# A causal mask moved to the scores of an attention, and planes of their own for the last expert's down weights

## The chip, the cores and the metric

The kernel runs on one core of a Trainium2 chip. The metric is the device time of one execution in microseconds (us). Five engines with queues of their own share the work: TensorE (PE; its weight loads are shown as PEld), VectorE (DVE), ScalarE (ACT), GpSimd (POOL) and SyncE (SP), which issues most of the transfers. They wait for each other through semaphores.

## What is computed

One inference step of a layer over 1024 prompt rows and 64 sample rows of 1024 numbers: an attention and a recurrent branch are merged, projected and normalised; then 64 experts, of which each row takes eight, and a last norm. The change touches two places of it. The first is the stick-breaking attention, eight heads of 128 columns:

```python
z = jnp.einsum('bqhd,bkhd->bhqk', q, k).astype(F32) / math.sqrt(SB_HEAD_DIM)
mask = k_pos[None, :] < q_pos[:, None]
log_keep = jnp.where(mask, jax.nn.log_sigmoid(-z), 0.0)
after = lax.cumsum(log_keep, axis=3, reverse=True) - log_keep
log_w = jnp.where(mask, jax.nn.log_sigmoid(z) + after, 0.0)
w = jnp.where(mask, jnp.exp(log_w), 0.0)
return jnp.einsum('bhqk,bkhd->bqhd', w.astype(v.dtype), v)
```

With softplus(z) = max(z, 0) + ln(1 + exp(-|z|)), log_keep is -softplus(z), and w is exp(z - C), where C is the sum of softplus over the keys from s to the query's own. The second place is the down projection of an expert:

```python
hb = jax.nn.silu(xb @ w_gate[e]) * (xb @ w_up[e])
return y.at[toks].add((hb @ w_down[e]) * ws[:, None]), None
```

## The kernel before

**Phases.** A mixer (`mixer`, some 1400 us) does the input projection, the attention and the recurrent branch (hgrn) head by head. A bridge follows (output projection, norm, routing, shared expert), then the experts (`experts`, from about 1668 us on), then the last norm (`last_norm`). Between phases all engines meet at a barrier. In each phase every engine has a program of its own, written out in order; semaphores tie them.

**The attention of a head.** Keys are on partitions, queries on columns. `attention_units` lists 14 units per head: for the upper half of the queries keys 7 to 0 (units 0 to 7, of which 0 to 3 touch the diagonal, with 128, 256, 384 and 512 columns), for the lower half keys 3 to 0 (units 8 to 11, all on the diagonal, with the same widths), and for the 64 sample rows unit 12 (64 keys and 64 columns, on the diagonal) and unit 13 (the cached keys). On the diagonal, the mask falls into the first 128 columns of a unit. A unit passes through these steps:

- PE, line 581: scores into one of two PSUM banks, Z. A bank is free again when the unit two before has been read out (`z_copied`).
- DVE `front`, L988: copy of the bank to `z` (five buffers), raising `z_copied`.
- ACT `front`, L782, L784, L786: absolute value, exp, ln into `l`.
- DVE `middle`, L996: l = max(z, 0) + l, the softplus. On the diagonal also L1000: the first 128 columns times `before`, which is 1 where a key comes before the query and 0 elsewhere. This raises `sp_done`.
- POOL, L1262 and L119: high and low part of l for exact products (`sph`, `spl`).
- PE `sums`, L598 and L599, then `carry`, L609 and L610: running sums over the keys, in PSUM. `carry(n)` waits for `arg_done` of unit n.
- DVE `back`, L1008: z minus the sum. On the diagonal also L1012: minimum with `cap`, which is 0 where a key counts and -1e30 elsewhere. This raises `arg_done`.
- ACT `back`, L792: exp. PE `values`, L626: times the values.

**Order around it.** In each iteration n of a head PE does scores of unit n + 3, then a piece of the input projection as filling (`fill`; lines 125 to 127, L550, L560), then `carry(n - 1)`, `sums(n)` and `values(n - 1)`. DVE does `front(n + 3)`, `middle(n + 2)`, its share of reading out the filling, `back(n)`, and beside it the gates of the recurrent branch (L1045 to L1059, 1088 columns wide or scans of 128). POOL also splits the weights of the projection (L119, 128x1024) and merges the head before (L1239 to L1248, 1088 wide). The last head has no next head to project for, so its later iterations have no filling but transposes.

**The end of the experts.** Down weights come as 128x2048 f32 numbers into `wd` (two buffers) and are split in two planes, `wdh` by ACT (`down_high`, L114) and `wdl` by DVE (`down_low`, L119). There is one pair of planes, so ACT waits for `d_done` of the expert before. PE multiplies three times (low rows by high plane, high by low, high by high; L125 to L127): twelve matmuls for an expert of at most 128 rows, which all experts from rank 50 on are. ACT scales the result by the rows' weights (`copy_rows`, L2306 and L2315), and POOL adds the rows to `ys_d` in HBM with an indirect DMA (L2214), each expert's after that of the expert before has landed. When all adds have landed, SP loads `ysum` (L2407) and the last norm runs. ACT's last rows of program are: gate and hidden of expert 63, copies of 62, `down_high(63)`, copies of 63.

## Time and profile before

| what | us |
|---|---|
| three runs | 2524.86, 2527.47, 2534.57 (median 2527.47) |
| profiled execution | 2527.42 |
| its span, first to last instruction | 2522.8 |
| TensorE busy | 2356.2 |
| VectorE busy | 1487.0 |
| ScalarE busy | 1049.8 |
| GpSimd busy | 1474.0 |
| mean granted clock of TensorE | 0.977 of full |

The span is what the trace shows; the time of the execution contains 4.6 us more around it. Busy shares of engines overlap. Where PE is busy throughout, other engines' time costs nothing; it counts where PE stands idle for them. The profile names for each idle time what ended it. The ends of matmuls are modelled, so idle times in front of matmuls are good to some tenths of a us. Lines are those of the kernel before.

### The profile page before, as it was taken

To read this page: it belongs to the slowest core of one execution; us is meant where nothing else is said; L and a number is where in the kernel's file an instruction comes from. 1 tells how busy PE (TensorE), PEld (TensorE's weight loads), DVE (VectorE), ACT (ScalarE), POOL (GpSimd) and SP (SyncE) were. 2 spreads that over 40 slices of the span, in tenths; PEclk is the share of its full clock that TensorE was granted. 3 is DMA by queue.
4 is the path that set the end of the run, shared out by engine and by line. 5 is a ranking of instruction groups with operands and counts; after the bars stand their busy time and mean duration, and the time that the engine had idled before them with its cause. 6 is when DMAs were issued, how large, how long until landed. Compare 5 with 4: busy or idle time off the path is not lost. (4 is left out here: it accounts for less than half of the span.)

```text
span 2522.8 us, 38184 instructions
## 1 busy us (share of the span) xinstructions
PE 2356.2 (93%) x14242; PEld 2121.9 (84%) x14242; DVE 1487.0 (59%) x2629; ACT 1049.8 (42%) x1731; POOL 1474.0 (58%) x1526
## 2 busy tenths in 40 slices
PE   4999999999999999999989699899999999999982
PEld 4889899898898998988969587569999999999981
DVE  7375665756757658567577689534444444455334
ACT  3352634525436245254362322123444444444334
POOL 6355574575646646656466446567666676776640
PEclk9999999999999999999999799899999999999996
DMA  5201111011011111110111432399999999999995
GB/s 175 73 27 43 39 40 58 28 36 56 28 43 48 36 56 36 34 48 31 39 38 77 159 119 84 116 238 299 322 326 328 341 343 345 342 347 355 359 346 179
DMA packets 210705, 380.64 MB, mean 151 GB/s; under 512 B 25794, under 2 KB 132670, under 8 KB 210010
## 3 DMA queue, kind: packets, MB, share of 16 engines
q1 hardware_dynamic: 180330, 302.31, 33.8%
q0 software_dynamic: 30192, 75.89, 12.6%
q8 instruction: 114, 1.87, 0.3%
q14 instruction: 69, 0.57, 0.1%
HBM read 310.78 MB, written 76.41 MB: 153 GB/s over the span
## 5 line engine op out<-in xcount | busy, mean ns | idle before, releaser
L125 PE MATMUL ps<-xTh,w_mix_low 128*128 128x368 f32 (+1 forms) x1728 | 596.7, 345 | 1.4 <-DVE xTl L119 1.4
L126 PE MATMUL ps<-xTl,w_mix_high 128*128 128x368 f32 (+1 forms) x1728 | 569.6, 330 | 0.0
L127 PE MATMUL ps<-xTh,w_mix_high 128*128 128x368 f32 (+1 forms) x1728 | 567.5, 328 | 0.0
L2202 POOL DMA_INDIRECT xg_early<-h_d,tabq_early x304 | 315.8, 1039 | 101.5 <-issue 86.3
L125 PEld LDWEIGHTS ps<-xTh,w_mix_low 128*128 128x128 f32 x1728 | 326.3, 189 | 11.1 <-issue 7.8
L126 PEld LDWEIGHTS ps<-xTl,w_mix_high 128*128 128x128 f32 x1728 | 326.6, 189 | 9.1 <-issue 6.3
L127 PEld LDWEIGHTS ps<-xTh,w_mix_high 128*128 128x128 f32 x1728 | 325.9, 189 | 0.0
L2214 POOL DMA_INDIRECT ys_d<-yo,tab_early x114 | 210.2, 1844 | 180.8 <-DMA ys_d<-yo,tab_early 91.2
L119 POOL TENSOR_TENSOR w_mix_low<-w_mix_raw,w_mix_high 128x1024 fp32r<-128x1024 f32 x72 | 175.1, 2432 | 123.7 <-ACT w_mix_high L114 88.4
L119 DVE TENSOR_TENSOR wdl<-wd_early,wdh 128x2048 fp32r<-128x2048 f32 x64 | 146.7, 2292 | 132.4 <-ACT wdh L114 82.9
L1282 POOL TENSOR_TENSOR x_m<-x_m,kh_m 128x128 f32<-128x128 f32 (+1 forms) x272 | 124.0, 456 | 144.8 <-ACT x_m L833 144.8
L2315 ACT ACTIVATE yo<-ps,wcol 128x512 f32<-128x512 f32 x228 | 156.2, 685 | 85.5 <-PE ps L127 30.9
L2243 PEld LDWEIGHTS ps<-xgT,wg_early 128*128 128x128 f32 x1376 | 181.8, 191 | 7.8 <-issue 3.3
L2243 PE MATMUL ps<-xgT,wg_early 128*128 128x144 f32 (+6 forms) x1376 | 183.6, 292 | 2.4 <-DVE xgT L2340 2.4
L2243 PE MATMUL ps<-xgT,wu_early 128*128 128x144 f32 (+6 forms) x1376 | 182.1, 291 | 0.0
L1262 POOL CAST sph_m<-l_m 128x128 fp32r<-128x128 f32 (+3 forms) x112 | 60.0, 535 | 203.4 <-PE ps L599 142.5
L2243 PEld LDWEIGHTS ps<-xgT,wu_early 128*128 128x128 f32 x1376 | 177.8, 190 | 0.0
L2351 DVE SCALAR_TENSOR_TENSOR yo<-ps,wcol,yo 16x512 f32<-16x512 f32 (+5 forms) x100 | 73.9, 739 | 144.1 <-ACT yo L2315 120.1
L1094 DVE TENSOR_TENSOR pm_m<-ps,masks 128x1024 f32<-128x1024 f32 (+1 forms) x72 | 83.2, 1155 | 112.2 <-PE ps L657 112.2
L1282 POOL TENSOR_TENSOR x_m<-x_m,hq_m 128x128 f32<-128x128 f32 (+1 forms) x272 | 140.7, 517 | 0.0
L1098 DVE TENSOR_REDUCE aT_m<-pm_m 128x128 f32<-128x1024 f32 (+1 forms) x72 | 136.6, 1897 | 2.5
L114 ACT ACTIVATE hTh<-hT 128x256 fp32r<-128x256 f32 x64 | 26.8, 418 | 265.8 <-DVE hT L2373 202.4
(366 smaller groups left out, 5024.5 us busy)
## 6 DMA issues: line engine op xcount, KB each, us to landing
wd_early<-in_w_exp_down SPq DMA_DIRECT2D x64, 1024.0 KB
wg_early<-in_w_exp_gate SPq DMA_DIRECT2D x82, 512.0 KB
wu_early<-in_w_exp_up SPq DMA_DIRECT2D x82, 512.0 KB
w_mix_raw<-in_w_in SPq DMA_DIRECT2D x72, 512.0 KB, 3.8
wg<-in_w_exp_gate SPq DMA_DIRECT2D x42, 512.0 KB
wu<-in_w_exp_up SPq DMA_DIRECT2D x42, 512.0 KB
xg_early<-h_d,tabq_early POOLq DMA_INDIRECT x316
mT_d<-gs_m SPq DMA_DIRECT2D x8, 544.0 KB, 2.7
```

What stands on the lines that cost most here:

```text
L119: return dve.tensor_tensor(lo, x, hi.bitcast(F32), ALU.subtract)
L125: pe.matmul(out, ll, rh, start=start, stop=False)
L126: pe.matmul(out, lh, rl, start=False, stop=False)
L127: return pe.matmul(out, lh, rh, start=False, stop=stop)
L1094: dve.tensor_tensor(pm[:m, j % 2, 0:s, 0:m], pp, masks[:m, 0:s, 0:m], ALU.mult).then_inc(masked, 1)
L1098: dve.tensor_reduce(aT[:m, j % 2, 0:m], pm[:m, j % 2, 0:s, 0:m].rearrange("p l t -> p t l"), AX.X, ALU.add).then_inc(a_done, 1)
L1282: pool.tensor_tensor(xs, xs, seg(q, LEVELS[i], side), ALU.mult).then_inc(x_done, 1)
L2202: pool.indirect_dma_start(out=xg[:, b, g, :], out_offset=None, in_=h2_d[:, :].rearrange("t (q n) -> (t q) n", q=4), in_offset=bass.Indirec ...
L2214: pool.indirect_dma_start(out=ys_d[:, :], out_offset=rows_of(e, j, m), in_=yo[:m, b, j, :], in_offset=None, compute_op=ALU.add, bounds_che ...
L2243: mm = pe.matmul(ps[:, bank[e % 2], f * cap:(f + 1) * cap], raw[e % DEEP][:, k, f * P:(f + 1) * P], xT[:, e % 2, k, 0:cap], start=k == 0, ...
L2315: act.activation(yo[:m, b, j, q * 512:(q + 1) * 512], ps[part, DB[n], :], ACT.Copy, scale=wcol[part, b, j:j + 1]).then_inc(y_ready, 1)
L2351: dve.scalar_tensor_tensor(out=out, in0=ps[:c2, DB[2 + q], :], scalar=wcol[:c2, b, 1:2], in1=out, op0=ALU.mult, op1=ALU.add).then_inc(y_me ...
```

## The change

The mask goes from the two places behind ACT and behind the sums to the reading of the scores: on diagonal units `front` copies the columns behind the first 128 (if any) and adds `cap` to the first 128 on their way out of PSUM. A masked score is then -1e30: its softplus is 0 and its weight exp(-1e30 - C) is 0. L1000 and L1012 and the two semaphores between them and their predecessors are gone. Nothing else of the attention's order is altered.

The last expert's down weights get two planes of their own, `last_planes`, in SBUF that only `ysum` of the last norm uses later. ACT rounds them right after the hidden rows of expert 63, ahead of the copies of expert 62, and waits no more for the matmuls of expert 62; DVE takes the difference ahead of its merge of expert 62. The memory of `ysum`, `gcol2` and `bcol2` is laid out in another order.

```diff
-                        dve.tensor_copy(z[:kr, u % 5, 0:wd], ps[:kr, Z[n % 2], 0:wd]).then_inc(z_copied, 1)
+                        own = kr if UN[n][5] else 0
+                        if own < wd:
+                            mm = dve.tensor_copy(z[:kr, u % 5, own:wd], ps[:kr, Z[n % 2], own:wd])
+                        if own:
+                            mm = dve.tensor_tensor(z[:kr, u % 5, 0:own], ps[:kr, Z[n % 2], 0:own], cap[:kr, 0:own], ALU.add)
+                        mm.then_inc(z_copied, 1)
...
-                        mm = dve.scalar_tensor_tensor(out=lt, in0=z[:kr, u % 5, 0:wd], scalar=0.0, in1=lt, op0=ALU.max, op1=ALU.add)
-                        if UN[n][5]:
-                            mm.then_inc(sp_raw, 1)
-                            dve.wait_ge(sp_raw, len(diag) * h + diag.index(n) + 1)
-                            mm = dve.tensor_tensor(lt[:, 0:kr], lt[:, 0:kr], before[:kr, 0:kr], ALU.mult)
-                        mm.then_inc(sp_done, 1)
+                        dve.scalar_tensor_tensor(out=lt, in0=z[:kr, u % 5, 0:wd], scalar=0.0, in1=lt, op0=ALU.max,
+                                                 op1=ALU.add).then_inc(sp_done, 1)
...
-                        mm = dve.tensor_tensor(zt, zt, ps[:kr, C, c0:c0 + wd], ALU.subtract)
-                        if UN[n][5]:
-                            mm.then_inc(arg_raw, 1)
-                            dve.wait_ge(arg_raw, len(diag) * h + diag.index(n) + 1)
-                            mm = dve.tensor_tensor(zt[:, 0:kr], zt[:, 0:kr], cap[:kr, 0:kr], ALU.min)
-                        mm.then_inc(arg_done, 1)
+                        dve.tensor_tensor(zt, zt, ps[:kr, C, c0:c0 + wd], ALU.subtract).then_inc(arg_done, 1)
...
-        last = [sb("gcol2", [P, D]), sb("bcol2", [P, D]), sb("ysum", [P, NT, D]), sb("norm2", [P, 10, NT]), yo[:, :, 0, :]]
+        with ExitStack() as before_sums:
+            last_planes = before_sums.enter_context(nc.sbuf_tensor("last_planes", [P, 2, 2, D], F32R))
+        last = [sb("ysum", [P, NT, D]), sb("gcol2", [P, D]), sb("bcol2", [P, D]), sb("norm2", [P, 10, NT]), yo[:, :, 0, :]]
+        last = last[1:3] + last[:1] + last[3:]
...
+        def down_planes(e):
+            return (wdh[:, :, :], wdl[:, :, :]) if e < NE - 1 else (last_planes[:, 0, :, :], last_planes[:, 1, :, :])
...
-                        high_w, low_w = (x[:, f, q * 512:(q + 1) * 512] for x in (wdh, wdl))
+                        high_w, low_w = (x[:, f, q * 512:(q + 1) * 512] for x in down_planes(e))
...
-                if e:
+                if e and e < NE - 1:
                     act.wait_ge(d_done, 2 * upto[e])
-                split_high(act, wdh[:, :, :], wd[:, e % 2, :, :]).then_inc(dh, 1)
+                split_high(act, down_planes(e)[0], wd[:, e % 2, :, :]).then_inc(dh, 1)
...
                 hidden_high(e)
+                if e == NE - 1:
+                    down_high(NE - 1)
                 if e:
                     copy_rows(e - 1)
-            down_high(NE - 1)
             copy_rows(NE - 1)
...
-                split_low(dve, wdl[:, :, :], wd[:, e % 2, :, :], wdh[:, :, :]).then_inc(dl, 1)
+                high_w, low_w = down_planes(e)
+                split_low(dve, low_w, wd[:, e % 2, :, :], high_w).then_inc(dl, 1)
...
+            down_low(NE - 1)
             merge(NE - 2)
-            down_low(NE - 1)
             merge(NE - 1)
```

**Where instructions move.** DVE in the first half of a head's attention, here `back(1)` to `back(2)` of the first head: before, and then with the change (where line numbers differ a little: L989 and L991 are the new `front`, L1000 is the softplus that was L996).

```order
L1008 TENSOR_TENSOR z_m<-z_m,ps 128x256
L1012 TENSOR_TENSOR z_m<-z_m,cap 128x128
L988 COPY z_m<-ps 128x512
L996 SCALAR_TENSOR_TENSOR l_m<-z_m,l_m 128x512
L941 COPY bT_m<-ps 128x352
L1008 TENSOR_TENSOR z_m<-z_m,ps 128x384
L1012 TENSOR_TENSOR z_m<-z_m,cap 128x128
```

```order
L1008 TENSOR_TENSOR z_m<-z_m,ps 128x256
L989 COPY z_m<-ps 128x512
L1000 SCALAR_TENSOR_TENSOR l_m<-z_m,l_m 128x512
L940 COPY bT_m<-ps 128x352
L1008 TENSOR_TENSOR z_m<-z_m,ps 128x384
```

Nothing of the mask stands behind L1008 any more. DVE in the second half of the same head's attention, `front(10)` to `back(8)`, before and with the change:

```order
L988 COPY z_m<-ps 128x384
L996 SCALAR_TENSOR_TENSOR l_m<-z_m,l_m 128x256
L1000 TENSOR_TENSOR l_m<-l_m,before 128x128
L1008 TENSOR_TENSOR z_m<-z_m,ps 128x512
L1054 TENSOR_TENSOR lsa_m<-lsa_m,tmp_m 128x1088
L988 COPY z_m<-ps 128x512
L996 SCALAR_TENSOR_TENSOR l_m<-z_m,l_m 128x384
L1000 TENSOR_TENSOR l_m<-l_m,before 128x128
L1008 TENSOR_TENSOR z_m<-z_m,ps 128x128
L1012 TENSOR_TENSOR z_m<-z_m,cap 128x128
```

```order
L989 COPY z_m<-ps 128x256
L991 TENSOR_TENSOR z_m<-ps,cap 128x128
L1000 SCALAR_TENSOR_TENSOR l_m<-z_m,l_m 128x256
L1008 TENSOR_TENSOR z_m<-z_m,ps 128x512
L1049 TENSOR_TENSOR lsa_m<-lsa_m,tmp_m 128x1088
L989 COPY z_m<-ps 128x384
L991 TENSOR_TENSOR z_m<-ps,cap 128x128
L1000 SCALAR_TENSOR_TENSOR l_m<-z_m,l_m 128x384
L1008 TENSOR_TENSOR z_m<-z_m,ps 128x128
```

The read-out of a diagonal unit is two instructions now, and the factor and the minimum are gone. ACT at the end of the experts, from the gate of expert 63 (`sl`) on, before and with the change:

```order
L2295 ACTIVATE sl<-ps 128x256
L114 ACTIVATE hTh<-hT 128x256
L2306 ACTIVATE wcol<-tabw_early 128x2
L2315 ACTIVATE yo<-ps,wcol 128x512 x2
L114 ACTIVATE wdh<-wd_early 128x2048
```

```order
L2296 ACTIVATE sl<-ps 128x256
L114 ACTIVATE hTh<-hT 128x256
L114 ACTIVATE last_planes<-wd_early 128x2048
L2307 ACTIVATE wcol<-tabw_early 128x2
L2316 ACTIVATE yo<-ps,wcol 128x512 x2
```

The rounding of the last down weights stands ahead of the copies of expert 62 instead of behind them.

## Rows read from the trace of the kernel before

**Rows 1.** The page's busy times of the engines, share and count.

```profile
PE 2356.2 (93%) x14242; PEld 2121.9 (84%) x14242; DVE 1487.0 (59%) x2629; ACT 1049.8 (42%) x1731; POOL 1474.0 (58%) x1526
```

**Rows 2.** Waits of PE, whole span: total us, times, longest.

```profile
PE ps L609 <- DVE z_m L1012: 19.3, 16, 4.9
...
PE ps L626 <- ACT z_m L792: 8.8, 21, 0.7
```

**Rows 3.** Groups of DVE by shape (busy us, mean ns), then z's view (min/median/max).

```profile
L1012 DVE TENSOR_TENSOR z_m<-z_m,cap 128x128 f32<-128x128 f32 x64 | 46.8, 731 | 2.2
...
L1000 DVE TENSOR_TENSOR l_m<-l_m,before 128x128 f32<-128x128 f32 x64 | 18.7, 292 | 2.2
...
L988 DVE COPY z_m<-ps 128x384 f32<-128x384 f32 x16 | 8.8, 551 | 0.0
...
L1008 DVE TENSOR_TENSOR z_m<-z_m,ps 128x128 f32<-128x128 f32 x16 | 4.5, 283 | 6.7 <-PE ps L599 6.7
...
L1008 DVE TENSOR_TENSOR z_m<-z_m,ps x112: 202/553/690, 113.2 to 1334.4; 128x512 f32<-128x512 f32 x48, 128x128 f32<-128x128 f32 x16, 128x256 f32<-128x256 f32 x16, 128x384 f32<-128x384 f32 x16
```

**Rows 4.** Timeline of head 1, unit 2: start us, us, instruction, idle before.

```profile
285.66 0.55 DVE L1008 TENSOR_TENSOR z_m<-z_m,ps 128x384 f32<-128x384 f32 x1 [2.87 <-PE ps L599]
285.80 2.48 POOL L1241 TENSOR_TENSOR gh_m<-gh_m,oT_m 128x1088 f32<-128x1088 f32 x1
...
286.25 2.18 DVE L1012 TENSOR_TENSOR z_m<-z_m,cap 128x128 f32<-128x128 f32 x1
...
288.49 0.45 PE L609 MATMUL ps<-spl_m,trir 128*128 128x384 f32 x1 [0.95 <-DVE z_m L1012]
```

**Rows 5.** Timeline: PE at units 9 and 11 of head 1, PEld in head 2.

```profile
325.52 0.39 PE L609 MATMUL ps<-spl_m,trir 128*128 128x256 f32 x1 [0.43 <-DVE z_m L1012]
...
333.24 1.12 PE L626 MATMUL ps<-z_m,vrow_m 128*128 128x512 f32 x2 [0.19 <-ACT z_m L792]
...
435.75 0.38 PEld L581 LDWEIGHTS ps<-qT_m,kT_m 128*128 128x128 f32 x2 [0.27 <-DVE z_m L988]
...
455.00 0.19 PEld L609 LDWEIGHTS ps<-spl_m,trir 128*128 128x128 f32 x1 [1.53 <-DVE z_m L1012]
```

**Rows 6.** Timeline of head 7, units 8, 9 and 12.

```profile
1316.81 0.33 PE L609 MATMUL ps<-spl_m,trir 128*128 128x128 f32 x1 [2.27 <-DVE z_m L1012]
...
1322.80 0.58 PE L609 MATMUL ps<-spl_m,trir 128*128 128x256 f32 x1 [4.87 <-DVE z_m L1012]
...
1324.47 2.31 DVE L996 SCALAR_TENSOR_TENSOR l_m<-z_m,l_m 64x64 f32<-64x64 f32 x1
```

**Rows 7.** The tail: timeline; an add's landing in the chain; a landing; the clock's stretch.

```profile
2456.26 0.41 SPq L2402 DMA_DIRECT2D bcol<-in_ln_b  x1
...
2466.02 0.42 ACT L114 ACTIVATE hTh<-hT 128x256 fp32r<-128x256 f32 x1 [3.70 <-DVE hT L2373]
...
2468.25 0.69 ACT L2315 ACTIVATE yo<-ps,wcol 128x512 f32<-128x512 f32 x1 [0.62 <-PE ps L127]
2468.83 1.90 ACT L114 ACTIVATE wdh<-wd_early 128x2048 fp32r<-128x2048 f32 x1
...
2470.76 2.29 DVE L119 TENSOR_TENSOR wdl<-wd_early,wdh 128x2048 fp32r<-128x2048 f32 x1 [3.86 <-ACT wdh L114]
...
2473.11 0.79 PE L125 MATMUL ps<-wdh,hTl 128*128 128x512 f32 x1 [4.90 <-DVE wdl L119]
...
2478.64 0.69 ACT L2315 ACTIVATE yo<-ps,wcol 128x512 f32<-128x512 f32 x1 [1.82 <-PE ps L127]
...
2479.60 1.54 POOL L2214 DMA_INDIRECT ys_d<-yo,tab_early  x1 [8.84 <-ACT yo L2315]
...
2469.21 6.27 DMA ys_d<-yo,tab_early
...
bcol<-in_ln_b SPq DMA_DIRECT2D x1, 512.0 KB, 8.1
...
2468.00:2523.00 55.00, 5.69 (x13) 3.79 (x12) 28.08 (x35) 25.47 (x51) 3.09 (x2) 0.56 0.54 177
```

More of the change, by code:

```diff
@@ L335, in mixer @@
     XE = np.cumsum([0] + EXPS).tolist()
-    diag = [n for n, u in enumerate(UN) if u[5]]
     with ExitStack() as c:
@@ L363, in mixer @@
         with Phase(nc, "arrived0 arrived1 rounded split mm_done act_read dve_read hn_in ck_in cv_in s_in v_out k_out s_out m_out "
-                       "z_done abs_done e_done l_done z_copied sp_raw sp_done hi_done lo_done c_done arg_raw arg_done w_done o_done "
+                       "z_done abs_done e_done l_done z_copied sp_done hi_done lo_done c_done arg_done w_done o_done "
                        "osb_copied pa pd diff_done exp_done eb_done qe_exp qe_done x_done p_done masked a_done ke_done ke_copied "
@@ L368, in mixer @@
                 arrived0, arrived1, rounded, split, mm_done, act_read, dve_read, hn_in, ck_in, cv_in, s_in, v_out, k_out, s_out, m_out,
-                z_done, abs_done, e_done, l_done, z_copied, sp_raw, sp_done, hi_done, lo_done, c_done, arg_raw, arg_done, w_done, o_done,
+                z_done, abs_done, e_done, l_done, z_copied, sp_done, hi_done, lo_done, c_done, arg_done, w_done, o_done,
                 osb_copied, pa, pd, diff_done, exp_done, eb_done, qe_exp, qe_done, x_done, p_done, masked, a_done, ke_done, ke_copied,
```

## The prediction

> **What bounds the kernel now.** I read the page first. TensorE (PE) is busy for 2356.2 us of the span of 2522.8 us [rows 1], so an edit on VectorE (DVE) or ScalarE (ACT) is worth only what it takes out of PE's idle time, or out of the end, where PE is no longer the last. The second view is the list of waits, for PE alone [rows 2]. Two of its rows belong to the attention: 19.3 us in 16 waits for the line that caps the masked arguments (L1012, removed by the change), and 8.8 us in 21 waits for ACT's exponential (L792). Third comes the timeline of one head, to see which unit each wait stands at. Units are numbered 0 to 13 within a head, as in the list of the kernel: 0 to 3 and 8 to 11 lie on the diagonal, 12 is the 64-wide diagonal of the sample.
>
> The waits repeat from head to head at the same places. At unit 2 of heads 1 to 7, PE waits 0.95 us [rows 4]; at unit 9 of heads 1 to 6 some 0.43 us, and at the values of unit 11 of heads 0 to 6 another 0.19 us [rows 5]. Head 7, which has no projections of a next head left to fill with, waits 2.27 and 4.87 us at units 8 and 9, and again at unit 10 [rows 6]. The tail is a chain by itself: PE's last matmuls, ACT's copy, the scatter-add, the last norm.
>
> **Part 1, the mask: what VectorE saves.** Per head nine diagonal units lose two instructions each: L1000 (mean 0.292 us at 128 columns) and L1012 (mean 0.731 us) [rows 3]. 64 of each with 128 columns make 46.8 + 18.7 = 65.5 us of DVE time. What comes in: in six units of a head, front's single copy becomes a copy of the columns behind the diagonal and an addition on the first 128. A copy of 384 takes 0.551 us, an operation of 128 with a PSUM input 0.283 us [rows 3]; the slope between them is 0.268 us for 256 columns, so each instruction has some 0.15 us that does not depend on width, and splitting costs that: 48 x 0.15 = 7.2 us. In units 0, 8 and 12 an addition takes the place of a copy, at the same price. DVE gets about 58 us back, none of it worth anything by itself: DVE is busy 59% of the span.
>
> **What of it is on PE's path.** L1012 averages 0.731 us for work that L1000, same width and also from SBUF alone, does in 0.292: it is held up. In head 1 it begins at 286.25, lasts 2.18 us and ends just behind GpSimd's (POOL's) L1241 at 288.28 [rows 4], while L1008 before it, on a wider tile but with one input in PSUM, takes 0.55. Over all 112 units L1008 never took more than 0.690 us [rows 3]. So I cost the new addition, which reads PSUM and cap, as L1008 and not as L1012.
>
> The Trainium skill (SBUF — State Buffer, section Who interferes with whom) says that a DVE instruction with two SBUF inputs contends with a GpSimd instruction that reads SBUF, and that one with at most one such input does not. By that rule the new addition is never held up, and the rows on L1008 agree. Another rule of the Trainium skill speaks against the move: the page VectorE: DVE Perf Modes, section on the TRN2 errata, gives a PSUM source 120 fixed cycles against 58 from SBUF, which at 0.96 GHz would put some 65 ns on each of the 72 additions, 4.7 us of DVE in all. The trace differs: 0.283 us with a PSUM input beside 0.292 without.
>
> Unit by unit then, for PE:
> - **Unit 2, heads 1 to 7.** The argument is ready when L1008 ends, 285.66 + 0.55 = 286.21, before PE has finished its fill (it sits idle from 287.54). The whole wait goes. Its idle row says 0.95 us; the weight load in front of it (head 2's row) shows 1.53 us [rows 5], some of which is there in undisturbed steps too. Between 0.95 and 1.53 I take 1.1, since the ends of matmuls are modelled: 7 x 1.1 = 7.7 us.
> - **Unit 9, heads 1 to 6.** Both removed instructions and the stall of L1012 lie in front; 0.43 by the idle row, up to about 0.7 with the modelled end; I take 0.6: 3.6 us.
> - **Unit 11, heads 0 to 6.** ACT's exponential starts some 0.3 us earlier, more than the 0.19 us waited: 7 x 0.2 = 1.4 us.
> - **ACT's other waits** in [rows 2] (up to 0.7 us, at unit 7, where ACT is busy with other work, not with the mask) stay.
> - **Cost.** At a head's start nothing fills: the scores of unit 3 need the bank of unit 1, whose read-out is now two instructions. The weight load of head 2 waits 0.27 us for it [rows 5], so the 0.12 to 0.15 us show in full: 8 x 0.12 = 1.0 us lost. Later units have three units of lead, and a fill of some 4 us, as cover.
> - **Head 7.** A chain on DVE. L996 of unit 10, ahead of it all, is held up by POOL in either kernel. Then L1000 and L1012 are missing before unit 8's argument (0.7 us), once more before unit 9's (1.0 us in all, since a scan behind POOL's merge takes part of it back), and before unit 10's (1.2 us). There L996, 64 columns, takes 2.31 us behind POOL [rows 6]; if it now slips in ahead of POOL's merge the gain is 3.5 us. I take 1.2 us, because POOL's chain starts from the same event and moves ahead too.
>
> Sum: 7.7 + 3.6 + 1.4 - 1.0 + 1.2 = 12.9 us. What follows the mixer (bridge, experts) starts behind a barrier, so I let it move as a whole.
>
> **Part 2, the last expert's planes.** Before: ACT rounds the last expert's weights at 2468.83, only when PE is done with expert 62 (1.90 us), DVE takes the difference (2470.76, 2.29 us), PE starts at 2473.11, ACT's last copy starts at 2478.64 and takes 0.69, and POOL's last add (line 2214) starts at 2479.60 [rows 7]. Now the rounding needs no free buffer and comes right behind hTh (2466.02 + 0.42), ahead of the copies of expert 62. ACT 2466.4 to 2468.3; DVE to 2470.7; PE starts at 2470.75, 2.4 us earlier. Who waits behind it: the two copies of expert 62, which need 0.5 + 2 x 0.69 from 2468.3, so 2470.15 instead of 2468.94. Its add goes out at 2470.4 instead of 2469.21, and lands 6.27 us later, 2476.65 instead of 2475.48. The last add waits for that landing and for the last copy. The last copy: with the spacing PE has now (2473.11 to 2478.64, 5.53 us, after an idle time of 4.9 us; the granted clock averages 0.56 from 2468 on), 2470.75 + 5.53 + 0.69 = 2477.0; if the shorter idle time (2468.2 to 2470.75) leaves the clock at 2.4 GHz, half of that spacing, about 2474.2, and the landing is last. The add starts at 2477.2 or 2476.9: 2.4 to 2.7 us gained, I take 2.6. The transfer that could spoil it: the weights of expert 63, queued ahead of bcol, which is issued at 2456.26 and lands 8.1 us later [rows 7], by 2464.4; they are needed at 2466.4. DVE's merges of experts 62 and 63 are empty (capacity 128). What is late next is the landing of the add of 62; everything behind the last add moves with it.
>
> **The forecast.** The profiled execution took 2527.42 us, 4.6 more than its span and the same as the median of 2527.47, so it stands for it. 2527.4 - 12.9 - 2.6 = 2511.9 us.
>
> **Rivals.**
> 1. *The gain is handed on.* DVE's next instructions (L996, the scans) also read SBUF alone; held up in L1012's stead, they could release PE no sooner elsewhere, and the weight splits on POOL could be late once heads are shorter. For it: ACT's waits of 8.8 us show other work that is nearly late. Against: no row of PE's waits names a weight split in the heads. It gives units 9 and 11 and head 7 back and half of unit 2: 2527.4 - 3.9 + 1.0 - 2.6 = 2521.9. I give 25%.
> 2. *The tail does nothing.* The rounding at 2466.4 holds up ACT's copies of expert 62, while the last weights arrive later than I think. They are there at 2468.83 at the latest, as ACT did not wait then [rows 7]. Copies then end at 2472.5, the add of 62 lands at 2479.1, and the last add starts no earlier than 2479.3: 0.3 us gained, 2514.2. 10%.
> 3. *Head 7 slips through.* L996 of unit 12 gets ahead of POOL's merge: 2.3 us more, 2509.6. 8%.
> 4. *Slower.* The new addition is held up by POOL as L1012 is, in spite of its PSUM input: 72 additions of 0.731 instead of 0.283 us are 32 us more of DVE, ahead of z_copied, where both ACT and PE wait. If all of it shows, 2511.9 + 32 = 2544 us; it decides from 15.5/72 = 0.22 us of visible delay for each. Against it: the greatest L1008 of 0.690. 5%, with 2544 us.
>
> **How the numbers follow.** Forecast case 52%: 2511.9, by the unit bounds 2509 to 2515. No more than 0.5% (12.6 us, about what a measurement of this kernel can tell from no change) means that the line is at 2514.8. Runs of the same kernel lie 2524.9 to 2534.6, so a few us of noise straddle it. Faster by over 0.5%: nine tenths of the forecast case (47%), half of rival 2 (5%), rival 3 (8%): 0.60. Same: 0.36, rival 1 above all. Slower: 0.04, the larger part of rival 4. The range goes from 2506 (rival 3 with the upper bounds) to 2522, where rival 1 stands; outside lie rival 4 and noise.
>
> **What would show it.** In the new profile PE's waits in the attention for DVE's L1008 are gone in heads 1 to 6, the distance of head to head (unit 2's wait stands at 288.49 in head 1, and 166.5 us on in head 2) falls from 166.5 to about 164.8 us, the new L991 stays under 0.3 us on average, head 7 still shows three waits, each about 0.3 to 0.7 us shorter, and the last add starts 2.4 to 2.7 us earlier, measured from the end of PE's last gate and up matmuls. Wrong would be: L991 with a tail of 1 us and more; a new row of PE waiting for z_m at the scores; heads as long as before.

## The result and the profile after

The kernel before took 2524.86 us and the changed one 2506.38 us (medians of 5 runs each, 2522.52 to 2534.57 and 2505.42 to 2508.33); the ratio is 0.992, with an interval of 0.990 to 0.993. The forecast was 2511.9 us, 15.5 us below the profiled run of before. The change took 18.5 us off the median, and 22.0 us lie between the two profiled runs (2527.42 and 2505.42), which the traces account for. The 13 runs of the kernel before that were taken beside the experiments have a median of 2526.36 us; from there it is 20.0 us.

The page of the changed kernel, busy times and then waits of PE (total us, times, longest), beside [rows 1, 2]:

```profile
PE 2349.7 (94%) x14242; PEld 2119.6 (85%) x14242; DVE 1423.6 (57%) x2533; ACT 1049.3 (42%) x1731; POOL 1494.1 (60%) x1526
...
PE ps L608 <- DVE z_m L1008: 7.7, 3, 3.7
PE ps L625 <- ACT z_m L791: 7.5, 14, 0.7
...
PE ps L580 <- DVE z_m L991: 3.5, 1, 3.5
PE ps L125 <- DVE last_planes L119: 2.4, 1, 2.4
```

PE waited 16 times for the masked argument and now waits 3 times, all in head 7. ACT's exponential is waited for 14 times and not 21: unit 11's waits are gone, those of units 7 and 13 stay. The scores wait once for L991, at unit 2 of head 0, 3.5 us; before, they waited as long there for L988.

Where the 22.0 us of the two profiled runs lie, read from the start of one and the same step in each timeline:

| Stretch | before | after | difference | forecast |
|---|---|---|---|---|
| start of the span to the scores of unit 2 in head 0 | 105.26 | 103.26 | 2.00 | 0 |
| from there to unit 7's values in head 7 | 1207.90 | 1193.08 | 14.82 | 11.7 |
| from there to the end of head 7's attention | 22.42 | 22.00 | 0.42 | 1.2 |
| from there to the first down matmul of expert 62 | 1129.65 | 1130.32 | -0.67 | 0 |
| from there to the last add | 14.37 | 12.21 | 2.16 | 2.6 |
| from there to the end of the span | 43.2 | 42.7 | 0.5 | 0 |
| outside the span | 4.6 | 1.8 | 2.8 | 0 |

(The end of head 7's attention is the start of its first L1081, after: L1076, on DVE.) Two of these stretches have nothing to do with a wait in the attention or the tail, and the forecast had neither: the first and the last.

**The heads.** DVE and PE of the changed kernel at head 1, unit 2, answering [rows 4] (start us, us, instruction, idle before):

```profile
283.30 0.55 DVE L1008 TENSOR_TENSOR z_m<-z_m,ps 128x384 f32<-128x384 f32 x1 [2.87 <-PE ps L598]
...
283.44 2.52 POOL L1236 TENSOR_TENSOR gh_m<-gh_m,oT_m 128x1088 f32<-128x1088 f32 x1
...
284.73 0.62 PE L608 MATMUL ps<-spl_m,trir 128*128 128x384 f32 x1
```

POOL's merge still runs at the same place, from 283.44 to 285.96, but no DVE instruction with two SBUF inputs stands between L1008 and PE. L608 carries no idle time in front. Two rows from heads 1 and 2 give the distance of head to head, at unit 7's wait:

```profile
310.84 1.13 PE L625 MATMUL ps<-z_m,vrow_m 128*128 128x512 f32 x2 [0.66 <-ACT z_m L791]
...
475.14 1.12 PE L625 MATMUL ps<-z_m,vrow_m 128*128 128x512 f32 x2 [0.66 <-ACT z_m L791]
```

475.14 - 310.84 = 164.30 us, where it was 166.52. From start to start of the matmuls around each unit, the 2.2 us are 1.20 at unit 2, 0.69 at unit 9 and 0.35 at unit 11, less 0.02 for the split front at unit 3's scores. The idle rows had said 0.95, 0.43 and 0.19 [rows 4, 5]: each shows 0.16 to 0.26 us less than what came back.

For unit 11 the rest is a second wait. In the kernel, `sums(n)` also waits for `arg_done`, that of the unit before it (`pe.wait_ge(arg_done, u0 + n)`), so in iteration 12 PE stood for L1012 of unit 11 twice: in front of the weight load of `sums(12)`, and in front of `values(11)`. The profile puts the first down to POOL, whose L119 had ended at 332.24, while L1012 ended at 332.52. Head 1, two rows before the change and the load after it:

```profile
332.23 0.29 DVE L1012 TENSOR_TENSOR z_m<-z_m,cap 128x128 f32<-128x128 f32 x1
...
332.63 0.18 PEld L598 LDWEIGHTS ps<-spl_m,trir 64*128 64x128 f32 x1 [0.33 <-POOL spl_m L119]
```

```profile
328.19 0.18 PEld L597 LDWEIGHTS ps<-spl_m,trir 64*128 64x128 f32 x1 [0.17 <-issue]
```

The load waits 0.16 us less, and 0.16 + 0.19 is the 0.35 that came back. In the run below that keeps the minimum it waits 0.33 us again, in the one that keeps the factor 0.17.

**What DVE's new instructions cost.** Groups of DVE by shape (busy us, mean ns), beside [rows 3]:

```profile
L1000 DVE SCALAR_TENSOR_TENSOR l_m<-z_m,l_m 128x512 f32<-128x512 f32 x48 | 52.4, 1092 | 0.0
...
L991 DVE TENSOR_TENSOR z_m<-ps,cap 128x128 f32<-128x128 f32 x64 | 18.1, 282 | 0.8
```

L991 takes 0.282 us, as L1008 did with a PSUM input (0.283), and never more than 0.292 in its 72 instances. By the rule of the Trainium skill on who interferes with whom (SBUF — State Buffer), an operation with one SBUF input is not held up beside POOL, and the trace agrees. L1000, the old L996, reads SBUF twice and is now held up more: its 512-wide form went from a mean of 910 to 1092 ns. It stands two units ahead of the sums that need it.

**The tail** of the changed kernel, answering [rows 7]: ACT, DVE, PE and POOL, then the landing of the add of expert 62 in the chain:

```profile
2449.45 0.42 ACT L114 ACTIVATE hTh<-hT 128x256 fp32r<-128x256 f32 x1 [3.70 <-DVE hT L2376]
2449.77 1.91 ACT L114 ACTIVATE last_planes<-wd_early 128x2048 fp32r<-128x2048 f32 x1
...
2451.71 2.29 DVE L119 TENSOR_TENSOR last_planes<-wd_early,last_planes 128x2048 fp32r<-128x2048 f32 x1 [1.39 <-ACT last_planes L114]
...
2454.06 0.50 PE L125 MATMUL ps<-last_planes,hTl 128*128 128x512 f32 x1 [2.42 <-DVE last_planes L119]
...
2457.11 0.69 ACT L2316 ACTIVATE yo<-ps,wcol 128x512 f32<-128x512 f32 x1 [0.62 <-PE ps L127]
...
2453.34 6.79 DMA ys_d<-yo,tab_early
...
2460.87 1.54 POOL L2215 DMA_INDIRECT ys_d<-yo,tab_early  x1 [5.45 <-DMA ys_d<-yo,tab_early]
```

PE now waits 2.42 us where it waited 4.90, and its matmuls then follow at 0.23 us, the spacing at 2.4 GHz (granted clock 1.00 from 2454 to 2458). The last copy starts at 2457.11, 3.0 us before the add of expert 62 has landed (2453.34 + 6.79 = 2460.13). That landing is what the last add waits for.

### The profile page after: what moved, and what is told of

Its sections match the earlier page's. It is cut to its first block and busy times, and to the rows that moved or that the text cites. A ratio compares the mean times of both kernels' runs of the same rounds, so it can differ in the third digit from the quotient of the medians.

```text
span 2503.6 us, 38087 instructions
## 1 busy us (share of the span) xinstructions
PE 2349.7 (94%) x14242; PEld 2119.6 (85%) x14242; DVE 1423.6 (57%) x2533; ACT 1049.3 (42%) x1731; POOL 1494.1 (60%) x1526
## 5 line engine op out<-in xcount | busy, mean ns | idle before, releaser
L119 POOL TENSOR_TENSOR w_mix_low<-w_mix_raw,w_mix_high 128x1024 fp32r<-128x1024 f32 x72 | 182.3, 2532 | 121.2 <-ACT w_mix_high L114 88.2
L119 DVE TENSOR_TENSOR wdl<-wd_early,wdh 128x2048 fp32r<-128x2048 f32 x63 | 144.4, 2292 | 130.4 <-ACT wdh L114 77.9
L1257 POOL CAST sph_m<-l_m 128x128 fp32r<-128x128 f32 (+3 forms) x112 | 68.1, 608 | 173.9 <-PE ps L598 133.4
```

Source lines behind the costliest of these rows:

```text
L119: return dve.tensor_tensor(lo, x, hi.bitcast(F32), ALU.subtract)
```

## The experiments

Edits that stand in the diff of the change are named there; the others are shown. Distances of head to head are of unit 7's values, the mean of six (166.46 us before, 164.25 in the changed kernel). "Tail" is from the first down matmul of expert 62 to the last add.

### Each half alone

The kernel before with the three edits of the mask (front, middle, back on VectorE), and the kernel after with these three as they were before.

> The mask part alone, the last expert's planes as before. My theory: heads shorten as in the full change (from 166.52 to 164.30 us from head to head, seven times, plus about half a us in head 7), the tail stays at 14.4 us from PE's first down matmul of expert 62 to the last add: 15 to 16 us faster than before, ratio 0.9938. Rival: the planes part is worth more than the 2.2 us that the tail shows, because the whole kernel gained 18.5 us in the medians: then this one gains 12 us or less, ratio 0.995 or above.

> The planes part alone, the mask as before. My theory: the heads stay at 166.52 us, the tail (first down matmul of expert 62 to the last add) falls from 14.4 to about 12.2 us: 2 to 3 us faster, ratio 0.999. Rival: new memory addresses of ysum and the gain rows, or the early rounding, change more than the tail: 5 us and more either way, ratio outside 0.998 to 1.000 beyond its interval.

Measured: the mask alone 2508.1 us (4 runs, 2503.64 to 2515.59) beside 2526.36 (13 runs), ratio 0.993 (0.991 to 0.995), head to head 164.25 us, tail 14.20. The planes alone 2524.44 us (10 runs), ratio 0.999 (0.998 to 1.001), head to head 166.42, tail 11.83. The halves don't touch each other. The mask is the change; the planes are some 2 us, which the medians can't tell from nothing but the traces can. By the medians the mask alone gave 18.3 us, more than the 15 to 16 expected, since that sum too left out what lies outside the span (below).

### Which removed instruction gives which wait back

The changed kernel with the minimum behind the argument again; the masked scores make it needless, so the output is the same:

```diff
-                        dve.tensor_tensor(zt, zt, ps[:kr, C, c0:c0 + wd], ALU.subtract).then_inc(arg_done, 1)
+                        mm = dve.tensor_tensor(zt, zt, ps[:kr, C, c0:c0 + wd], ALU.subtract)
+                        if UN[n][5]:
+                            mm.then_inc(arg_raw, 1)
+                            dve.wait_ge(arg_raw, len(diag) * h + diag.index(n) + 1)
+                            mm = dve.tensor_tensor(zt[:, 0:kr], zt[:, 0:kr], cap[:kr, 0:kr], ALU.min)
+                        mm.then_inc(arg_done, 1)
```

> The full change, but the minimum with cap behind the sums (two SBUF inputs) is kept; only the factor is gone. My theory: the minimum is what PE waited for, because GpSimd holds it up. At unit 2 it is held up as before and 1.2 us of wait come back in each of heads 1 to 7, at unit 11 most of 0.35, at unit 9 at least half of 0.69: the distance of heads is 165.9 to 166.5 us. Rival (each instruction costs only its own 0.3 us): 164.9 us or less.

The changed kernel with the factor behind the softplus again, in the same manner (the multiplication by `before`, with `sp_raw`):

> The full change, but the factor on the softplus (two SBUF inputs) is kept; only the minimum is gone. My theory: the factor stands behind the softplus of units whose sums come two iterations later, so it is covered: the distance of heads is 164.3 to 164.5 us, as in the full change. Rival: DVE's total matters, and 24 us of DVE coming back show by half or more: 165.4 us and above.

Measured: with the minimum 2515.5 us, head to head 165.84; with the factor 2505.16 us, head to head 164.28. The rows of PE at unit 2 and unit 11 of head 1 with the minimum kept, and of the DVE instruction in front of the first:

```profile
284.38 2.18 DVE L1013 TENSOR_TENSOR z_m<-z_m,cap 128x128 f32<-128x128 f32 x1
...
286.61 0.45 PE L609 MATMUL ps<-spl_m,trir 128*128 128x384 f32 x1 [0.95 <-DVE z_m L1013]
...
330.71 1.13 PE L626 MATMUL ps<-z_m,vrow_m 128*128 128x512 f32 x2 [0.19 <-ACT z_m L792]
```

The minimum brings the waits of units 2 and 11 back at their old sizes; only unit 9's is gone, 0.6 us a head. That was not expected (half of unit 9's or more was to return, 165.9 us and above): there either removal is enough. The factor brings nothing back in heads 1 to 6. In head 7 it costs: PE waits 1.77, 4.04 and 2.76 us there, where the changed kernel waits 1.43, 3.72 and 2.51. So in heads 1 to 6 taking out the minimum, the one instruction that stood behind PE's last answer, gives all 2.2 us by itself, and taking out the factor alone gives 0.6.

### Why the minimum took 2.18 us

The kernel before, with POOL's first merge of a head (L1239 and L1241) issued two units later:

```diff
-                        if h and n in (3, 10, 11):
-                            merge(h - 1, (3, 10, 11).index(n))
+                        if h and n in (5, 10, 11):
+                            merge(h - 1, (5, 10, 11).index(n))
```

> The kernel before, mask and planes as they were; only GpSimd's first merge of the head before (gain and product, 3.5 and 2.5 us) is done two units later. My theory: the minimum of unit 2 was held up by that merge and nothing else, so its 2.18 us fall below 0.8 and the 1.2 us of PE at unit 2 go without any edit of the mask: heads of 165.2 to 165.5 us, unless the merge now holds up a later unit that PE waits for. Rival: the wait at unit 2 comes from the length of DVE's program there: heads stay at 166.4.

The changed kernel with the scores copied whole and the mask added afterwards, from SBUF to SBUF:

```diff
-                        own = kr if UN[n][5] else 0
-                        if own < wd:
-                            mm = dve.tensor_copy(z[:kr, u % 5, own:wd], ps[:kr, Z[n % 2], own:wd])
-                        if own:
-                            mm = dve.tensor_tensor(z[:kr, u % 5, 0:own], ps[:kr, Z[n % 2], 0:own], cap[:kr, 0:own], ALU.add)
+                        mm = dve.tensor_copy(z[:kr, u % 5, 0:wd], ps[:kr, Z[n % 2], 0:wd])
+                        if UN[n][5]:
+                            mm.then_inc(sp_raw, 1)
+                            dve.wait_ge(sp_raw, len(diag) * h + diag.index(n) + 1)
+                            mm = dve.tensor_tensor(z[:kr, u % 5, 0:kr], z[:kr, u % 5, 0:kr], cap[:kr, 0:kr], ALU.add)
```

> The full change, but the mask is added by a second instruction that reads z and cap both from SBUF, after a copy of the whole width, instead of on the way out of PSUM. My theory: two SBUF inputs are what GpSimd holds up. The new addition averages 0.5 us and more with a longest one of 2 us, against 0.28 for the form with PSUM; it stands ahead of z_copied with three units of lead, so most is covered, and heads take 164.5 to 165.5 us. Rival: the form doesn't matter, only the place does: mean below 0.33 us, heads at 164.3 to 164.5.

Measured, the merge later: DVE and PE at unit 2 of head 1, and PE at unit 9:

```profile
286.12 0.29 DVE L1012 TENSOR_TENSOR z_m<-z_m,cap 128x128 f32<-128x128 f32 x1
...
286.96 0.62 PE L609 MATMUL ps<-spl_m,trir 128*128 128x384 f32 x1
...
324.17 0.39 PE L609 MATMUL ps<-spl_m,trir 128*128 128x256 f32 x1 [0.44 <-DVE z_m L1012]
```

The same instruction takes 0.29 us with no merge beside it, PE's wait at unit 2 is gone, and head to head is 165.25 us: 1.2 less than before, with the mask untouched. POOL's merge was the whole of unit 2. The time of this run was 2528.49 us all the same. It was 8 us ahead at the load of mT_d behind the heads (1408.01 and 1416.09). In the bridge DVE waited 14.38 us at L1770 for something that the trace names only as remote, and was 1.7 us ahead when it went on (1630.73 and 1632.46); at the first down matmul of expert 62 it was 2.1 us behind (2467.28 and 2465.23). It is one run; whether these losses come with the edit or were an accident stays open.

Measured, the mask in SBUF: 2507.23 us, head to head 164.50. The group of the new instruction and PE's waits for it:

```profile
L992 DVE TENSOR_TENSOR z_m<-z_m,cap 128x128 f32<-128x128 f32 x64 | 39.8, 622 | 2.2
...
PE ps L581 <- DVE z_m L992: 5.8, 8, 3.9
```

Here the mask is held up by POOL as the minimum was (622 ns on average, 282 in the changed kernel, 21.7 us more of DVE in all), and PE waits 0.28 us more a head for it at the scores of unit 3, which makes head to head 0.25 us longer. Rival 4 gave such an addition 32 us. It isn't the PSUM input that makes the change pay but the place: at the front of a unit, three units ahead of PE, a stall of DVE is covered.

### What the split of the copy costs

The changed kernel, with the columns behind the diagonal copied in two halves:

```diff
-                            mm = dve.tensor_copy(z[:kr, u % 5, own:wd], ps[:kr, Z[n % 2], own:wd])
+                            cut = own + (wd - own) // 2 if own else wd
+                            mm = dve.tensor_copy(z[:kr, u % 5, own:cut], ps[:kr, Z[n % 2], own:cut])
+                            if cut < wd:
+                                mm = dve.tensor_copy(z[:kr, u % 5, cut:wd], ps[:kr, Z[n % 2], cut:wd])
```

> The changed kernel with one more piece in front of six units of each head: the columns behind the diagonal are copied in two halves instead of one, 48 instructions more on VectorE, about 0.15 us each. It asks about the term of -1.0 us in the sum (8 x 0.12). Theory A, as forecast: the read-out of unit 1 is on PE's path at a head's start, because the scores of unit 3 need its bank; another piece then lengthens the distance of head to head by 0.12 to 0.15 us, from 164.3 to 164.4 or 164.5, and the span by 1.0 to 1.2 us. Theory B, after reading the trace of the changed kernel: the wait for unit 1 is covered but for 0.02 us; the distance stays at 164.2 to 164.3 and the span changes by less than 0.5 us, the start of head 0 apart.

Measured: 2506.46 us, head to head 164.29, where the changed kernel has 164.25. 48 more pieces cost at most 0.04 us a head; four other kernels with this mask lie between 164.20 and 164.26. An instruction more ahead of unit 3's scores is nearly covered; only with the held-up addition of the run above does the place show. The span grew by 1.1 us (2504.7 and 2503.6) where less than 0.5 was expected, but that lies between the attention and expert 62 (1131.48 us in place of 1130.32), not in the heads.

### Where the last planes are rounded

The changed kernel with the rounding behind the copies of expert 62, and with both planes earlier (the high plane in front of the hidden rows' rounding of expert 63, the low plane in front of L2376 of that expert):

```diff
-                if e == NE - 1:
-                    down_high(NE - 1)
                 if e:
                     copy_rows(e - 1)
+            down_high(NE - 1)
             copy_rows(NE - 1)
```

> The full change, but the rounding of the last down weights stands behind the copies of expert 62 again, as before; the planes of their own stay. My theory: in the old order ACT reached the rounding only at the end of the copies, which themselves wait for PE, so the freed planes gain nothing: from the first down matmul of expert 62 to the last add 14.0 to 14.4 us, PE stands 4.9 us and its clock falls. Rival: the buffer was what held it: 12.2 us as in the full change.

```diff
                 silu(e)
-                hidden_high(e)
                 if e == NE - 1:
                     down_high(NE - 1)
+                hidden_high(e)
...
+                if e == NE - 1:
+                    down_low(NE - 1)
                 dve.wait_ge(s_done, e + 1)
...
-            down_low(NE - 1)
```

> The full change with the last rounding between ACT's silu and the rounding of the hidden rows of expert 63, and DVE's difference ahead of the product of the hidden rows: in the profile both engines stand idle there for over 2 us. If the last weights have landed by then (theory), the copies of expert 62 come as in the kernel before, the add of 62 goes out 4.0 us after the first down matmul instead of 4.7, the last add is bound by its landing alone, PE has no gap: first down matmul of 62 to the last add 10.5 to 11.5 us. Rival: the weights land later than ACT's silu; ACT then waits for them and holds up the hidden rows: the distance is 12 us or more and ACT shows a wait for the transfer.

Measured: tail 13.73 us with the old place and 10.70 with the earlier one; 12.21 in the changed kernel, 14.37 before (whole runs: 2504.77, 2506.19 us). PE's first two steps with the last planes, at the old place:

```profile
2454.63 0.80 PE L125 MATMUL ps<-last_planes,hTl 128*128 128x512 f32 x1 [4.90 <-DVE last_planes L119]
2455.22 0.63 PE L126 MATMUL ps<-last_planes,hTh 128*128 128x512 f32 x1
```

and at the earlier one, with POOL's last add:

```profile
2454.22 0.47 PE L125 MATMUL ps<-last_planes,hTl 128*128 128x512 f32 x1
2454.53 0.39 PE L126 MATMUL ps<-last_planes,hTh 128*128 128x512 f32 x1
...
2461.96 1.54 POOL L2215 DMA_INDIRECT ys_d<-yo,tab_early  x1 [5.17 <-DMA ys_d<-yo,tab_early]
```

Planes of their own are worth nothing if the rounding stays where it was. PE's wait is again 4.90 us, and from the first down matmul of expert 62 to that of expert 63 it is 7.88 us, as in the kernel before. The 0.6 us came from the clock, which rose again for the last three matmuls (0.23 us apart instead of 0.43) and not at all before the end in the kernel before; 14.0 to 14.4 us had been expected. All thirteen traces, each time from the first down matmul of expert 62 (us):

| rounding of the last planes | kernels | first down matmul of 63 | last copy | last add |
|---|---|---|---|---|
| behind the copies of 62 | before, mask alone, merge later, planes at the old place | 7.88 | 12.41 to 13.41 | 13.37 to 14.37, mean 13.92 |
| ahead of them | changed, planes alone, factor or minimum kept, mask in SBUF, more pieces, padded (below) | 5.40 | 8.45 to 10.06 | 11.83 to 12.21, mean 12.04 |
| ahead of the hidden rows | planes earlier, the combination below | 2.96 | 5.99, 6.00 | 10.70, 10.72 |

In the first group the last add waits for the last copy, so the clock counts; in the others it waits for the landing of the add of expert 62, and the clock does not. It did fall in the second group: after the same wait of 2.4 us the matmuls followed at 0.23 us in the changed kernel and the one with the factor, and at 0.43 us for five to eight of their eleven steps in the other five, and the last add came no later for it. The move is worth 1.9 us on these means and a further move another 1.3, since the copies of expert 62, and so its add, are then free of the rounding. The planes of their own are what makes the move possible.

### The time outside the span

A profiled run takes some us more than its span. For the kernel before this was 4.0 to 4.9 us in each of its runs, for the changed one 1.6 to 2.2. The changed kernel with 96 more instructions for VectorE, where it idles:

```diff
             merge(NE - 1)
+            for i in range(96):
+                dve.memset(pad[:, i:i + 1], 0.0)
```

> The changed kernel with 96 more instructions on VectorE, one-column memsets of a tile that nothing reads, behind its last merge and ahead of the last norm, where VectorE is idle for some 12 us (96 x 0.06 = 5.8 us). VectorE then has 2629 instructions, as many as before the change. It asks where 2.8 us outside the span went: so far 28 runs of programs with 2629 VectorE instructions took 4.0 to 4.9 us more than their span, and 17 of programs with 2533 to 2605 took 1.6 to 2.2 us more. Theory A, the number of instructions decides: this run takes 4.0 to 4.9 us more than its span. Theory B, it has to do with the attention's instructions themselves: 1.6 to 2.2 us. By either the span stays within 1 us of 2503.6, but for the start of head 0.

(It counts 28 and 17 runs; there were 26 and 14.) Measured: 2507.69 us, span 2502.8, so 4.9 us outside. The table has all the kernels:

| instructions of VectorE | kernels | runs | time less span |
|---|---|---|---|
| 2533 | changed, mask alone, both places of the planes, the combination below | 15 | 1.6 to 2.2 us |
| 2557, 2581, 2605 | mask in SBUF, more pieces, factor or minimum kept | 4 | 1.8 to 1.9 us |
| 2629 | before, planes alone, merge later | 33 | 4.0 to 4.9 us |
| 2629 | changed with 96 memsets | 1 | 4.9 us |

The time outside follows the number of instructions that VectorE's profile counts, not what they are: somewhere between 2605 and 2629 it steps by 2.8 us. That memsets do it too rests on one run, but no run lies between 2.2 and 4.0. Whether it is VectorE's count or that of the whole program isn't separated, as the other engines' counts are the same in all these kernels, and what the step consists of the trace doesn't show.

### A combination

The waits that the change leaves in each head, for ACT at units 7 and 13, have the same form as those it removed: an engine does something else just as PE's answer comes. This kernel has the earlier planes, and takes one step ahead of the evacuation beside it, on ACT at unit 7 and on DVE at unit 13:

```diff
+                        if n == 7:
+                            back(n)
                         evacuate(*S.attn[h][n])
-                        if n < NU:
+                        if n < NU and n != 7:
                             back(n)
```

> The changed kernel with three moves and no other operation: the last expert's planes are rounded earlier (the high one before the hidden rows of expert 63 are rounded, the low one before the hidden rows of 63 are formed), ScalarE takes the exponential of unit 7 ahead of the evacuation that stands there, and VectorE takes the argument of unit 13 ahead of its evacuation. Theory: PE's waits of 0.66 us at unit 7 and of 0.41 us at unit 13 go, some 7 x 0.66 + 8 x 0.4 = 7.8 us, and the tail is 1.5 us shorter (10.7 us from the first down matmul of expert 62's successor group to the last add, as in the run of that move alone): head to head 163.2 to 163.4 us, about 2497 to 2499 us in all, a ratio of 0.988 to 0.990. Rival: the evacuations that now stand behind are on PE's path themselves, and the next projection waits for their bank by as much; then head to head stays at 164.2 us and only the tail's 1.5 us are gained, 2504 to 2506 us.

Measured: 2497.01 us (4 runs, 2495.73 to 2497.41) beside 2526.49 for the kernel before, ratio 0.988 (0.986 to 0.990), tail 10.72 us. Head to head, counted here by the last scores of heads 0 to 6 since no wait is left to count by, is 162.96 us, and 164.23 in the changed kernel by the same count. Its waits of PE for the units are down to head 7's and the start of head 0:

```profile
PE ps L608 <- DVE z_m L1010: 9.3, 3, 3.9
PE ps L580 <- DVE z_m L993: 3.5, 1, 3.5
```

## Why the prediction came out as it did

The mechanism held, and none of the rivals was the case; the sum was too small. Two steps of it failed. The terms for the heads (units 2, 9 and 11 less the split front) came to 11.7 us and measured 14.8. And the 4.6 us around the span were carried over unchanged, a term put at nothing without a reason, where 2.8 us went. The median fell 5.5 us below the forecast, and the profiled run 6.5: 3.1 in the heads, 2.8 outside the span, 2.0 in front of head 0 (luck) and 0.5 behind the last add, less 0.8 in head 7, 0.4 in the tail and 0.7 between the attention and the tail. Step by step:

- **Unit 2, forecast 7 x 1.1.** It was 1.20 a head, and held up by POOL's merge, as the run with the merge later shows. **Unit 9, 6 x 0.6:** 0.69. **Unit 11, 7 x 0.2:** 0.35. All three terms were sized too small, because they were taken from the idle rows. For units 2 and 9 I allowed 0.15 and 0.17 us for the modelled ends of matmuls where 0.25 and 0.26 came back beyond the row; that the modelled ends are the whole of that is likely but not shown. For unit 11 the row was only the second of two waits for the same argument, and the first, in front of `sums(12)`, was overlooked.
- **The split front, 8 x 0.12 lost.** The term that failed by most in proportion: 0.02 us a head. I took the wait of a weight load (0.27 us [rows 5]) as a sign that every delay there shows in full. The run with more pieces gives at most 0.04 us for 0.15 us of work.
- **Head 7, 1.2 us.** 0.42 between the two profiled runs. The waits did shrink (2.27, 4.87 and 2.83 before; 1.43, 3.72 and 2.51 after), the first two by more than the 0.3 to 0.7 us that the signs named, and unit 10's carry came 1.46 us earlier, counted from unit 7's values. A good microsecond of it was lost behind, where PE's clock came back to 2.4 GHz later among the matmuls of units 11 to 13. Those of unit 11, before and then after:

```profile
1332.12 1.13 PE L626 MATMUL ps<-z_m,vrow_m 128*128 128x512 f32 x2
```

```profile
1314.14 1.87 PE L625 MATMUL ps<-z_m,vrow_m 128*128 128x512 f32 x2
```

  From unit 7's values to the end of head 7's attention, six kernels with the same mask change took 20.55 to 22.08 us (changed 22.00, planes at the old place 22.08, more pieces 21.89, planes earlier 20.85, padded 20.58, mask alone 20.55), and 22.42 and 22.73 in the two with the old mask (the combination took 22.14 and merge later 23.09, but they also move other work in this stretch). The means are 21.33 and 22.58, 1.25 us apart, so the forecast fits them and the 0.4 lies within the spread; with six traces against two this is a hint and no more.
- **The tail, 2.6 us.** 2.16. ACT's rounding, DVE's difference and PE's start came as worked out. That the clock stayed up was luck (it fell in five of seven such traces) and changed nothing. The landing of the add of expert 62 was last, as said, but it took 6.79 us and POOL started 0.7 later still, where the sum had 6.27 and 0.25. On the means of the table above the move gave 1.9 us.
- **Not in the sum at all: 2.8 us outside the span.** I set the time around the span as given, 4.6 us. With 96 counted instructions fewer on VectorE it was 1.8 us; what it consists of stays open. This is one of the two largest misses; the other is the 3.1 us of the heads.
- **Not in the sum either: 2.0 us in front of head 0**, where nothing was changed. The stretch of 40 to 60 us, before and then after (span, PE, PEld, DVE, ACT, POOL, granted clock, DMA share, GB/s):

```profile
40.00:60.00 20.00, 17.62 (x103) 17.30 (x102) 15.30 (x29) 8.42 (x16) 12.84 (x17) 0.91 0.41 144
```

```profile
40.00:60.00 20.00, 17.31 (x113) 16.71 (x112) 16.62 (x31) 8.98 (x16) 13.97 (x17) 1.00 0.40 145
```

  It doesn't go by the kernel. Of the thirteen traces here three have 0.91 in this stretch, the changed kernel with the planes earlier among them, and ten have 1.00, the kernel before with the merge later among them. So it stands between two profiled runs, and the medians need not have it: 22.0 less 2.0 is the 20.0 us between the median of 2526.36 and that of the changed kernel.

Rival 1, that the gain is handed on, was right in one part: POOL's hold-up did move to the next instruction with two SBUF inputs (L1000, 910 to 1092 ns). But that one is two units ahead of PE's use of it, and nothing was given back: head to head fell by all of 2.2 us. Rival 2 is refuted by ACT's rows of the tail, rival 3 by head 7's waits, and rival 4 by L991's 282 ns; the run with the mask in SBUF shows that even a held-up addition would have cost some 2 us and not 32.

## What to carry to other kernels

Look for the instructions that stand behind the last answer of the bounding engine, and move their work to a place where it has lead; there even a slower form of it costs next to nothing, while a 0.3 us instruction on the return path can be stretched to 2 us by another engine's work on the same memory. Size a wait by the distance from start to start of the instructions around it, or by the distance of loop pass to loop pass, since the idle row understates it; and look in the code for every instruction that waits on the same semaphore, since the profile may put one of two such waits down to another engine. Before a difference in a chain's end is put down to an edit, see whether TensorE's clock did it. And compare the time outside the span too when an edit changes an engine's instruction count.

## What the runs showed of the hardware

- The time around the span went with the number of instructions counted on VectorE, with a step of 2.8 us between 2605 and 2629 (1.6 to 2.2 us in 19 runs, 4.0 to 4.9 in 34).
- The idle time in front of a matmul was 0.25 and 0.26 us less than what its removal gave back (0.95 and 0.43 against 1.20 and 0.69).
- An instruction on DVE with two SBUF inputs waited out POOL's: 0.29 us for the minimum without POOL's merge beside it, 2.18 with it, and it ended 0.15 us behind POOL's (288.43 and 288.28); with a PSUM input, L991 took 0.282 us on average at 128 columns and 0.292 at most in 72.
- After one and the same wait of 2.4 us PE's matmuls of 512 columns followed at 0.23 us (2.4 GHz) in two traces and mostly at 0.43 us (1.2 GHz) in five; after 4.90 us they began at 0.43 us in all four, and came back to 0.23 us before the end in two. In head 7, the same instructions drew 1.5 us more or less by when the clock came back.
